# One down step moved ahead of the third tile's last product in a feed-forward stage

**Profiler page.** One profiled execution on the slowest core, in us unless ns is written; L12 is line 12 of the kernel. 1 busy time (PEld: TensorE's weight loads), 2 busy tenths in 40 slices (PEclk: granted clock), 3 DMA queues, 4 the chain that ended last, 5 costly groups with the idle time before them and its releaser, 6 DMA issues.

```text
span 2016.8 us, 23859 instructions
## 1 busy us (share of the span) xinstructions
PE 2004.2 (99%) x9352; PEld 1672.6 (83%) x9352; DVE 1476.3 (73%) x1284; ACT 937.8 (47%) x996; POOL 189.9 (9%) x179
## 2 busy tenths in 40 slices
PE   9999999999999999999999999999999999999998
PEld 7788888898788888888888888888999988888887
DVE  6987888737588887876987877665643479878785
ACT  6444544444355444445544444453333264444452
POOL 2000000002210000001100000010545420000000
PEclk9999999999999999999999999999999999999999
DMA  6544454463435455544444544454434434444442
GB/s 208 177 162 141 145 169 136 145 202 133 171 112 191 143 167 171 165 146 159 143 147 149 162 142 159 155 175 148 153 121 141 141 126 158 161 142 161 141 141 100
DMA packets 188614, 307.93 MB, mean 153 GB/s; under 512 B 16419, under 2 KB 88355, under 8 KB 188374
## 3 DMA queue, kind: packets, MB, share of 16 engines
q1 hardware_dynamic: 180390, 291.15, 43.5%
q0 software_dynamic: 4016, 13.67, 2.1%
q10 hardware_dynamic: 4096, 1.58, 0.3%
HBM read 273.31 MB, written 7.86 MB: 139 GB/s over the span
## 4 chain that ended last, share of the span: by engine, by line
PE 96%; DVE 1%; DMA 1%; issue 1%; ACT 1%; SPq 0%; POOL 0%; DVEq 0%; POOLq 0%; ACTq 0%
PE bank L1789 14%; PE bank L1790 14%; PE bank L1791 14%; PE bank L1733 11%; PE bank L1735 11%; PE bank L1734 11%; PE bank L1674 4%; PE bank L1673 4%; PE bank L1672 4%; PE bank L1723 2%; PE bank L1725 2%; PE bank L1724 2%; PE bank L2017 1%; PE bank L1659 1%; DVE wlo_sb L999 1%; PE bank L1868 1%
## 5 line engine op out<-in xcount | busy, mean ns | idle before, releaser
L999 DVE TENSOR_TENSOR wlo_sb<-raw_sb,whi_sb 128x2048 fp32r<-128x2048 f32 (+1 forms) x327 | 743.6, 2283 | 329.5 <-ACT whi_sb L624 329.4
L624 ACT ACTIVATE whi_sb<-raw_sb 128x2048 fp32r<-128x2048 f32 (+1 forms) x327 | 620.6, 1909 | 609.7 <-PE bank L1791 206.6
L1789 PE MATMUL bank<-whi_sb,xhi_sb 128*128 128x512 f32 x784 | 305.0, 389 | 0.0
L1790 PE MATMUL bank<-wlo_sb,xhi_sb 128*128 128x512 f32 x784 | 305.0, 389 | 0.0
L1791 PE MATMUL bank<-whi_sb,xlo_sb 128*128 128x512 f32 x784 | 305.0, 389 | 0.0
L1733 PE MATMUL bank<-whi_sb,hhi_sb 128*128 128x512 f32 x768 | 299.0, 389 | 0.0
L1735 PE MATMUL bank<-whi_sb,hlo_sb 128*128 128x512 f32 x768 | 298.8, 389 | 0.0
L1734 PE MATMUL bank<-wlo_sb,hhi_sb 128*128 128x512 f32 x768 | 298.8, 389 | 0.0
L1789 PE MATMUL bank<-whi_sb,fhi_sb 128*128 128x512 f32 x448 | 177.9, 397 | 3.6 <-ACT z_sb L776 3.6
L1790 PE MATMUL bank<-wlo_sb,fhi_sb 128*128 128x512 f32 x448 | 174.6, 390 | 0.0
L1791 PE MATMUL bank<-whi_sb,flo_sb 128*128 128x512 f32 x448 | 174.4, 389 | 0.0
(11 more groups left out here) (217 smaller groups left out, 2727.5 us busy)
## 6 DMA issues: line engine op xcount, KB each, us to landing
raw_sb<-ffn_w_up SPq DMA_DIRECT2D x64, 1024.0 KB, 6.8
raw_sb<-ffn_w_down SPq DMA_DIRECT2D x64, 1024.0 KB, 5.0
raw_sb<-ffn_w_gate SPq DMA_DIRECT2D x62, 1024.0 KB, 5.3
raw_sb<-sgu_w_in SPq DMA_DIRECT2D x24, 1024.0 KB, 5.1
moved_sb<-turned_sb SPq DMA_DIRECT2D x448, 48.0 KB, 1.9
raw_sb<-sgu_w_out SPq DMA_DIRECT2D x12, 1024.0 KB, 4.8
raw_sb<-gla_w_in SPq DMA_DIRECT2D x11, 1024.0 KB, 5.2
raw_sb<-gla_w_out SPq DMA_DIRECT2D x4, 1024.0 KB, 4.8
```

Of the source, the lines that this page charges most:

```text
L624: act.activation(whi[:, slot_of[n], filled(n)], raws[raw_of[n]][:, filled(n)], ACT.Copy).then_inc(w_hi, 1)
L999: dve.tensor_tensor(wlo[:, slot_of[n], filled(n)], raws[raw_of[n]][:, filled(n)], whi[:, slot_of[n], filled(n)].bitcast(F32), ALU.subtract ...
L1789: pe.matmul(out, high, w_hi_part, start=first and k == 0, stop=False, skip_group_check=True)
L1790: pe.matmul(out, high, w_lo_part, start=False, stop=False, skip_group_check=True)
```

**Starting point.**

- time, median of 3: 2020.12 us (2019.72 to 2020.89)
- the profiled execution: 2018.64 us
- its span in the trace: 2016.8 us
- TensorE matmul busy: 2004.2 us (99%)
- TensorE weight load busy: 1672.6 us (83%)
- VectorE busy: 1476.3 us (73%)
- ScalarE busy: 937.8 us (47%)
- share of TensorE in the chain that ended last: 96%
- mean granted TensorE clock: 0.999

**Reference program.**

```python
def rms_norm(x, g):
    y = x * lax.rsqrt(jnp.mean(x * x, axis=-1, keepdims=True) + NORM_EPS)
    return y * g

def swiglu_ffn(x, w_gate, w_up, w_down):
    return (jax.nn.silu(x @ w_gate) * (x @ w_up)) @ w_down

# in each layer i, for both inputs:
h = swiglu_ffn(rms_norm(x, norm_pre[i, 0]), ffn_w_gate[i, 0], ffn_w_up[i, 0], ffn_w_down[i, 0])
x = x + 0.5 * rms_norm(h, norm_post[i, 0])
...  # token mixer
h = swiglu_ffn(rms_norm(x, norm_pre[i, 2]), ffn_w_gate[i, 1], ffn_w_up[i, 1], ffn_w_down[i, 1])
x = x + 0.5 * rms_norm(h, norm_post[i, 2])
```

**Change tried.** In blocks 2 to 6 (`between`) the first of the two down steps is issued before the two products of `Y2` instead of after them. On VectorE the gating of the third tile, which waits for `Y2`, comes after the next block's first two splits and first two sums instead of before them. Blocks 1 and 7, and the programs of the other engines, stay as they are.

```diff
                         gated_rows(b, c, 0, held_u2, ALL * f + NT * c + 1)
                         gated_rows(b, c, 1, held_u3, ALL * f + NT * c + 3)
-                        dve.wait_ge(step_mm, step_at(f, c, Y2))
-                        gated_rows(b, c, 2, banks[6][:, :], ALL * f + NT * c + 2)
+
+                        def third_tile():
+                            dve.wait_ge(step_mm, step_at(f, c, Y2))
+                            gated_rows(b, c, 2, banks[6][:, :], ALL * f + NT * c + 2)
+
+                        between = 1 < c < FC - 1
+                        if not between:
+                            third_tile()
                         split_chunk(at + DOWN + 2)
                         if c < FC - 1:
                             split_chunk(at + DOWN + 3)
                             sum_blocks(b, c + 1, S_COL)
                             sum_blocks(b, c + 1, S_ALL)
+                            if between:
+                                third_tile()
                             split_chunk(at + DOWN + 4)
                             lo_h(c)
                         else:
@@
                         pe.wait_ge(u_diff, diff_at(f, c, 1))
                         product(at + B22, form(3), other_bank, False).then_inc(step_mm, 1)
+                        between = 1 < c < FC - 1
+                        if between:
+                            pe.wait_ge(h_lo, ALL * f + NT * c)
+                            down(n0 + down_chunk(2 * c - 2), h_tiles(2 * c - 2), False)
                         pe.wait_ge(rows_silu, ALL * f + NT * c + 3)
                         product(at + S_COL, x_part(2, 0), sums_bank, True)
                         product(at + B22, form(4), sums_bank, False).then_inc(step_mm, 1)
                         if c == 1:
                             pe.wait_ge(g_sum, (FC - 1) * f + 1)
                             pe.wait_ge(rows_silu, ALL * f + NT + 2)
-                        pe.wait_ge(h_lo, ALL * f + NT * c)
-                        for i in (2 * c - 2, 2 * c - 1):
+                        if not between:
+                            pe.wait_ge(h_lo, ALL * f + NT * c)
+                        for i in (2 * c - 1,) if between else (2 * c - 2, 2 * c - 1):
                             if i < FB - 3:
                                 down(n0 + down_chunk(i), h_tiles(i), i == 0)
```

**Estimate beforehand.** TensorE was taken to bound the kernel, its matmuls busy for 99% of the span. To 2020 us came 306 us of idle time and 30 us for VectorE's late gate sum and the clock: 2356 us, range 2320 to 2400.

**After the run.** Change in run time: +17.3%.

The changed kernel takes 2368.79 us (median of 4 runs, 2366.90 to 2370.72) against 2020.51 us (2019.72 to 2020.89) for the kernel before: a ratio of 1.1726, 95% interval [1.1712, 1.1740]. It is 348 us slower, 17.4 us for each of the 20 blocks that the change touches.

What follows compares the result with a forecast made beforehand.

Steps and rivals of the forecast that it cites:

- Nothing waits at the change's place, so it can remove nothing: At the down step moved ahead of Y2, TensorE has no idle time to remove; cover behind Y2 shortens from 72 matmuls to 36.
- The splits and sums do not start during the moved down step: ScalarE's rounding of next B11 and B21 needs slots Y2 frees, so VectorE idles; sums end 11.0 us after rounding starts.
- A wait of 3.6 us at the next block's first product: Next B11 product can start at about 11.7 us, the remaining down step ends at 8.1: TensorE stands 3.6 us.
- A longer wait for the hold, behind the moved rows on ScalarE: Bank 6's hold follows the moved rows' split (24.7 us) and S_COL rounding; S_ALL starts at 28.9 us, after 13.6 us of matmuls.
- The case in which nothing would be lost: Third tile's gating and moves fit behind 36 matmuls, hold not delayed: 2020 us; chances 0.02 within 0.2%, 0.01 faster.
- a late gate sum: VectorE's gate sum coming late after the waits; 1.5 us each allowed for it and the clock, 30 us given.
- a falling clock: TensorE's granted clock, 1.00 before, may fall after idle time; 1.5 us each allowed for it and VectorE's sum, 30 us given.
- the idle term: TensorE's idle time at the next block's first product and S_ALL: 15.3 us in each of 20 blocks, 306 us.

**Why the prediction was right.**

**The main cause.** After `Y2`, the two products that give the third tile's up rows, a chain of nearly fixed length has to run before the next block's third product, `S_ALL`, may add into bank 6: the third tile's gating, 16 DMAs that move its transposed rows, ScalarE's split of those rows, its rounding of the next `S_COL` chunk, its hold of bank 6 (the copy that takes the first product out of the bank). Before the change it took 17.8 us by the trace (13.6 us from `Y2` to the split of the moved rows, 1.7, 1.9 and 0.6 us for the rest), and 96 matmuls, 21.8 us, covered it, with 4.0 us to spare. The change took 36 matmuls (8.2 us) out of the cover and put 11.0 us of splits and sums ahead of the gating. That gives 8.2 + 11.0 - 4.0 = 15.2 us of waiting in a block; the trace shows 3.64 + 11.17 = 14.8 us in the first block touched. The added waits (249.4 us in all) and 98.8 us more of matmul time, most of it at a lower clock behind the waits, are the 348 us. With ScalarE's split of the moved rows put behind the hold and the rest of the change kept, the time fell from 2368.8 to 2145.1 us and the wait for the hold from 180.0 to 3.0 us: that shows the link. It was an order of programs that cost, not more work: VectorE and ScalarE were as busy as before.

**Nothing waits at the change's place, so it can remove nothing.** Right. Matmuls were busy for 99% of the span, and TensorE's waits in the whole trace of before came to 6.7 us.

**The splits and sums do not start during the moved down step.** Right. ScalarE's rounding of the next block's first two chunks waits for the slots that `Y2` frees. After the change VectorE stood idle for 10.21 us ahead of the first split, and its sums ended 11.0 us after the first rounding began, as before. So VectorE could not use the time of the moved down step.

**A wait of 3.6 us at the next block's first product.** Right: 73.0 us in 20 blocks, 3.65 each. It exists only with both parts of the change. With the down step moved alone, or the gating late alone, this wait did not occur.

**A longer wait for the hold, behind the moved rows on ScalarE.** Right: the split of the moved rows was forecast 24.7 us after the first rounding and came at 24.6, the hold's end at 28.9 and came at 28.6 (first block touched). The wait was 11.17 us there and 8.8 us in the mean of the 20 blocks, because slow matmuls ahead of it took up a part of the time. The case in which nothing would be lost, the gating and the moves done behind the 36 matmuls that were left and the hold not delayed, fell with this: TensorE had 60 matmuls, 13.6 us, before `S_ALL`. The Trainium skill ("TensorE: Matmul & The Clock Gate", section "Architectural detail: the array is 16× 32×32, not 1× 128×128") says that ScalarE and VectorE keep strictly to the order of their queues; the trace agrees, with ScalarE idle for 11.63 us ahead of the moved rows while the product that the hold takes out of bank 6, 12 matmuls from 148.13 us, was over by 151 us and the moved rows came at 161.05.

**Each part alone.** With only the down step moved the kernel took 2144.5 us, with only the gating late 2199.0 us. The idle time was 3.9 and 6.8 us a block; the same balance gives 8.2 - 4.0 = 4.2 and 11.0 - 4.0 = 7.0. Each part alone may use up the 4.0 us to spare; both together have them only once. That is 4 us in each of 20 blocks, 80 us, by which the whole should exceed the sum of the parts. The measured excess is 47 us (348 against 123 + 178). The parts alone pay 48.1 and 45.0 us for slow matmuls, 93 us in sum, and the whole only some 54 us beside its waits (below; the slow matmuls behind its first wait fall into the second): 80 - 93 + 54 = 41 us, near the 47.

**What was sized too small: the clock.** The forecast put 306 us on idle time and 30 us on a late gate sum and a falling clock. In the first touched block, where the matmuls between the two waits ran at full speed, the waits sum to 14.8 us. Over the 20 blocks the two waits and the slow matmuls between them sum to 14.7 us in the mean (14.4 to 15.4), 294 us in all; in 249 of these TensorE stood idle. The other 54 us, 2.7 us a block, came on top. Some 44 of them, counted by the starts of the matmuls, are matmuls at the lower clock behind the second wait: `S_ALL`'s 12 matmuls took 5.2 us in the first touched block instead of 2.7. The remaining 10 us were not taken apart. The late gate sum cost nothing: the next product needs it, and it was there at 167.5 us, when `S_ALL`, begun at 165.06, would have been running until 167.8 even at full speed. So the idle term came out 12 us too large and the clock's, right in its kind, 24 us too small. The two misses cancel in part: the time came to 2368.8 us, 13 us above the forecast of 2356.

**What is left when both parts are taken back as far as they can be.** With the down step moved, the gating early and the moved rows split behind the hold, 2.0 us of waiting in a block remained until `S_ALL`'s chunk was split, and the kernel took 2104.4 us. That chain also starts at `Y2`: the slots of the next block's first two chunks are free only then. In the five forms that were run no time came below that of the kernel before. Other slots for these chunks, which would let the splits run during the moved down step, were not tried.

**What to carry to other kernels.**

Where the engine that sets the time does not wait, as here, a piece of its work moved ahead of a product removes no idle time; it shortens the cover of everything that must follow that product. Before such a move, write down the chain from the product to the next place where its result, or the buffer that it frees, is needed, through every engine's program order, and compare its length with the matmuls left behind it. Look also at what stands in front of the urgent piece on an in-order engine: here a hold of 0.6 us waited behind rows that no one needed yet, and that order was worth 224 of 348 us.

**What the runs showed of the hardware.**

- A wait of TensorE costs more than its length. In the whole change 39 of the 40 waits in the touched blocks (3.6 to 11.2 us) were followed by 6 to 14 matmuls that started 0.43 us apart, at a granted clock of 0.50 (the lower level, 1.2 GHz), against 0.23 us at 1.00 (2.4 GHz). In the three runs with one such wait in each of 20 blocks the matmuls were busy 45 to 52 us longer in sum, and not longer behind longer waits: 52.2 us behind waits of 3.6 us (the whole change with the moved rows split later), 48.1 behind 3.9 us (the down step moved alone), 45.0 behind 6.8 us (the gating late alone). By the starts of the matmuls that is 1.9 to 2.2 us for each wait in the mean of a run. The Trainium skill ("TensorE: Matmul & The Clock Gate", section "HAM oscillation — how this bites in real kernels") describes the same of a loop that waits in each tile: the clock falls every time anew. This trace agrees in 39 of the 40 waits: the mean granted clock fell from 0.999 to 0.936.
- Waits of the same length need not have the same consequence. After 3.64 us of idle time matmuls went on 0.23 us apart at 148.47 us of the trace, and 0.43 us apart at 212.95 us. Shorter waits can have it too: with the down step moved, the gating early and the moved rows split later, 9 of the 20 waits of 2.0 to 2.2 us for `S_ALL`'s chunk were followed by matmuls 0.43 us apart, the other 11 were not.
- The 16 DMAs that move a block's rows cost SyncE 10.68 us to issue, 0.67 us each, against a median of 1.9 us from issue to landing. ScalarE's split of the rows began 1.5 us after the last issue (159.53 to 161.05 us). Most of that link of the chain is the issuing, not the transfer.
